# A hybrid attention layer on eight cores: K projected before V, scores as fp32 quarters, weighing last

### Which function is being tuned?

```python
def reference(x, norm_gain, w_in, b_forget, q_norm_a, k_norm_a, q_norm_b, k_norm_b, sinks, rel_bias_table, w_out):
    # x: (1, 1024, 1024) f32; w_in: 1024 x 3336; 8 heads of 64 in each of the groups A and B
    h = rms_norm(x, norm_gain)
    qa, ka, va, ga, qb, kb, vb, gb, fb = split(h @ w_in)
    # A: window of 128 keys, 2 kv heads, learned sinks, T5 relative bias
    qa, ka = rms_norm(qa, q_norm_a), rms_norm(ka, k_norm_a)      # per head
    s = qa . ka / 8 + bias;  p = exp(s - m) / (sum(exp(s - m)) + exp(sink - m));  ya = p . va
    # B: causal over all 1024 keys, with cumulative log forget gates c
    qb, kb = rms_norm(qb, q_norm_b), rms_norm(kb, k_norm_b)      # per head
    c = cumsum(log_sigmoid(fb + b_forget))
    s = qb . kb / 8 + c_t - c_s, masked to s <= t;  yb = softmax(s) . vb
    y = concat(ya * silu(ga), yb * silu(gb))
    return x + y @ w_out
```

### Which lines change?

The first projection makes K and the forget columns; V's tiles V0 to V7 come later, between the own projections and the attention steps, and are scaled when they leave PSUM. K tiles are copied to SBUF and squared there, their 1/root is made for four tiles at a time as exp(-0.5 ln), GpSimd scales them, and they are transposed once into plain fp32 (no hi and lo). The scores of group B are plain fp32 matmuls with 64 rows (one head) and 64 columns (one chunk), so each takes a quarter of the array; one step handles a head pair with both chunks, in 6 matmuls of 512 columns. Group A's scores take the same form. The weighing of all four pairs stands after the last projection, followed by the output projection, column piece by column piece. Gates use tanh in place of the sigmoid; square roots are gone. The lo parts of the output weights go from GpSimd to VectorE, and the second half of the output weights loads into the place of the used keys.

```diff
-CHUNKS = ["V", "K", "SM", "QA", "QB", "GA", "GB", "WO0", "WO1"]
-SLOT = {"V": 0, "K": 1, "SM": 0, "QA": 0, "QB": 0, "GA": 0, "GB": 0, "WO0": 0, "WO1": 1}
-BEFORE = {"SM": "V", "QA": "SM", "QB": "QA", "GA": "QB", "GB": "GA", "WO0": "GB", "WO1": "K"}
+CHUNKS = ["KF", "V", "SM", "QB", "QA", "GA", "GB", "WO0", "WO1"]
+SLOT = {"KF": 0, "V": 1, "SM": 0, "QB": 0, "QA": 0, "GA": 0, "GB": 0, "WO0": 1, "WO1": 0}
+BEFORE = {"SM": "KF", "QB": "SM", "QA": "QB", "GA": "QA", "GB": "GA", "WO0": "V", "WO1": "GB"}
...
-            pool.wait_ge(s_proj, proj_no("SM"))
-            nc.gpsimd.memset(qa_diag[:, :, :, :], 0.0).then_inc(s_qaz, 1)
+            def norm_keys(t):
+                pool.wait_ge(s_rs, t // 4 + 1)
+                pool.wait_ge(s_kd, t + 1)
+                tile = k_b[:, t, :].rearrange("p (g d) -> p g d", d=HD)
+                nc.gpsimd.tensor_tensor(tile, tile, rs_of(f"K{t}").unsqueeze(2).to_broadcast([P, NH, HD]),
+                                        ALU.mult).then_inc(s_kk, 1)
+
+            gain_own(LOW)
+            gain_own(HIGH)
+            gain_own(REV)
+            for t in range(NT):
+                norm_keys(t)
 
             pool.wait_ge(s_spread, 64)
-            before = prob_a[:, :, 0, 0:CHUNK]
...
-            def mask_c(i):
-                p, u = UNITS[i]
-                pool.wait_ge(s_cin[i], 32)
-                mask = mask_high if u else mask_low
-                nc.gpsimd.tensor_tensor(c_keys(p, u), c_keys(p, u), mask[:, :, :], ALU.add).then_inc(s_cm, 1)
-
-            def split_out_lo(chunk):
-                for pair in range(4):
-                    ks, s = slice(2 * pair, 2 * pair + 2), SLOT[chunk]
-                    pool.wait_ge(s_whi, split_no(chunk, pair))
-                    nc.gpsimd.tensor_tensor(w_lo[s][:, ks, :], w_raw[:, ks, :], f32(w_hi[s][:, ks, :]),
-                                            ALU.subtract).then_inc(s_wolo, 1)
-
...
-            def scale_v(t):
-                act.wait_ge(s_xr, 1)
-                act.wait_ge(s_vd, t + 1)
-                act.wait_ge(s_va, t + 1)
-                nc.scalar.activation(v_b[:, t, :], v_b[:, t, :], ACT.Copy, scale=x_r[:, t:t + 1]).then_inc(s_vr, 1)
-
...
+            def rstd_keys(group):
+
+                act.wait_ge(s_ve, group + 1)
+                nc.scalar.activation(key_heads(ln, group), key_heads(ss, group), ACT.Ln).then_inc(s_ln, 1)
+                act.wait_ge(s_ln, group + 1)
+                nc.scalar.activation(key_heads(rs, group), key_heads(ln, group), ACT.Exp, scale=-0.5).then_inc(s_rs, 1)
...
-
-            for n in range(NH):
-                act.wait_ge(s_La, n + 1)
-                pr = prob_a[:, n // 2, n % 2, :]
-                nc.scalar.activation(pr, pr, ACT.Exp, scale=-1.0, bias=mx_a[:, n:n + 1],
-                                     accum_out=den_a[:, n:n + 1]).then_inc(s_Ea, 1)
-            act.wait_ge(s_as, 1)
-            nc.scalar.activation(es_a, es_a, ACT.Exp).then_inc(s_ae, 1)
+            split_hi("GA", [3])
+            store_v(3)
+            store_low(0)
+            store_last(0)
+            exp_a()
+            nc.scalar.preload_act_table_set("exp_and_others")
+            tanh_gate(0, gate_a)
+            exp_scores(1, 0)
+            exp_scores(1, 1)
             split_hi("GB", range(2))
-            store_turned("QB")
-            act.wait_ge(s_cw, 16)
-            sigmoid(0, "GA", sig)
+            store_probs_a()
+            store_v(4)
+            store_low(1)
+            store_last(1)
+            exp_scores(2, 0)
+            exp_scores(2, 1)
...
+            split_hi("WO0", range(3))
+            store_v(7)
+            split_hi("WO0", [3])
             store_y_hi(0)
-            store_turned("K7")
-            nc.scalar.activation(warm, x_r[:, 0:1], ACT.Exp)
-            exp_scores(1)
-            for s in range(2, NH + 3):
-                if 3 <= s < NH + 2:
-                    store_probs(s - 2)
-                if s < NH:
-                    exp_scores(s)
-                if 4 <= s < 8:
-                    split_hi("WO1", [s - 4])
-                if s in GATE_STEPS:
-                    store_gate_T(GATE_STEPS.index(s) + 1)
-                if s in Y_STEPS:
-                    store_y_hi(Y_STEPS.index(s) + 1)
-            store_y_hi(4)
+            tanh_gate(1, gate_b)
+            split_hi("WO1", range(2))
+            store_gate_T(1)
+            store_y_hi(1)
+            store_y_hi(2)
+            split_hi("WO1", range(2, 4))
...
+            scale_dens_b()
+            store_middle(3)
+            split_lo("WO0", range(4))
             store_y_lo(0)
-            scale_gate(0)
-            scale_gate(1)
-            for s in range(3, NH + 3):
-
-                if s < NH - 1:
-                    bias_scores(s)
-                if s - 2 < NH and UNITS[s - 2][1]:
-                    store_probs(s - 2)
-                if s == NH - 1:
-                    bias_scores(s)
-                if s <= NH:
-                    scale_gate(s - 1)
-                if s in Y_STEPS:
-                    store_y_lo(Y_STEPS.index(s) + 1)
-                if UNITS[s - 3][1]:
-                    store_weighed(s - 3)
-            store_y_lo(4)
+            set_gate(1, gate_b, rd_b, (s_rd, 4 * NP + 1))
+            split_lo("WO1", range(2))
+            weighed_b(1)
+            weighed_b(2)
+            store_y_lo(1)
+            store_y_lo(2)
+            split_lo("WO1", range(2, 4))
             dve.wait_ge(s_res, 16)
...
+            def scores(p):
+
+                pe.wait_ge(*turned_read("QB"))
+                pe.wait_ge(*turned_read("K7"))
+                if p == 0:
+                    pe.wait_ge(s_crow, 1)
+                elif p == 1:
+                    pe.wait_ge(s_L, unit_no(0, 1))
+                    pe.wait_ge(s_La, NH)
+                else:
+                    pe.wait_ge(s_L, unit_no(p - 1, 1))
+                for u in range(2):
+                    for r in range(2):
+                        mm = nc.tensor.matmul(score_bank(u)[seat(r, u), 0, :], qbT[half_rows(r), p, half_rows(u)],
+                                              kT[half_rows(r), 0:4, p, :], start=True, stop=True)
+                mm.then_inc(s_S, 1)
+                for r in range(2):
+                    mm = nc.tensor.matmul(score_bank(1)[seat(r, 1), 1, :], qbT[half_rows(r), p, half_rows(1)],
+                                          kT[half_rows(r), 4:8, p, :], start=True, stop=True)
+                mm.then_inc(s_S, 1)
+
+            def turn_probs(p, parts):
+                for part_name in parts:
+                    u, part, name = {"L": (0, 0), "H": (1, 0), "J": (1, 1)}[part_name] + (f"{part_name}{p}",)
+                    pe.wait_ge(s_E, unit_no(p, u))
+                    into_turn_bank(name)
+                    for k in range(4):
+                        last = turn(turned(name)[:, k, :], prob_b(p, u)[:, part, k * P:(k + 1) * P])
+                    last.then_inc(s_T, 1)
+
+            def scores_a():
+                pe.wait_ge(*turned_read("QA"))
+                pe.wait_ge(s_L, unit_no(0, 1))
+                for p in range(NP):
+                    for u in range(2):
+                        for r in range(2):
+                            mm = nc.tensor.matmul(ps[seat(r, u), HIGH_BANK + u, p * P:(p + 1) * P],
+                                                  qaT[half_rows(r), p, half_rows(u)], kTa[half_rows(r), u, :],
+                                                  start=True, stop=True)
+                mm.then_inc(s_Sa, 1)
...
+            def out_part(i, k):
+                b, cols_o = O_PIECES[i]
+                if k == 0:
+                    pe.wait_ge(s_L, unit_no(3, 1))
+                chunk = f"WO{b}"
+                if i < 2 and k % 2 == 0:
+                    pe.wait_ge(s_wlo, split_no(chunk, k // 2))
+                if i == 0:
+                    pe.wait_ge(s_ylo, [n + 1 for n, pairs in enumerate(Y_PARTS) if pairs.start <= k < pairs.stop][0])
+                s = SLOT[chunk]
+                mm = three(out_piece(i), yT_hi[:, k, :], yT_lo[:, k, :], w_hi[s][:, k, cols_o], w_lo[s][:, k, cols_o],
+                           k == 0, k == NK - 1)
+                if k == NK - 1:
+                    mm.then_inc(s_o, 1)
...
-            pe.wait_ge(s_vd, 6)
+            pe.wait_ge(s_xlo, 2 * NK + 3)
+            turn_normed("K0")
+            turn_normed("K1")
             own("QB")
+            turn_normed("K2")
+            turn_normed("K3")
+            turn_normed("KA")
+            values(2)
+            for t in range(4, NT):
+                turn_normed(f"K{t}")
+            turn_normed("QB")
+            pe.wait_ge(s_kn, kn_no("QB"))
+            own("QA")
+            scores(0)
+            values(3)
             turn_normed("QA")
-            keys(3)
-            turn_normed("K2")
-
-            pe.wait_ge(s_thi, normed_no("QA"))
-            pe.wait_ge(s_crow, 1)
-            pe.wait_ge(s_tbe, 1)
...
+            turn_probs(0, "LH")
```

(233 more changed lines are left out.)

1038 lines of the change are left out of this document (463 added, 575 removed).

### What does the profiler show before the change?

One profiled execution on the slowest core, in us unless ns is written; L12 is line 12 of the kernel. 1 busy time (PEld: TensorE's weight loads), 2 busy tenths in 40 slices (PEclk: granted clock), 3 DMA queues, 4 the chain that ended last, 5 costly groups with the idle time before them and its releaser, 6 DMA issues.

```text
span 187.5 us, 3193 instructions; the slowest of 8 cores (183.0 to 187.5 us)
## 1 busy us (share of the span) xinstructions
PE 173.9 (93%) x1206; PEld 152.7 (81%) x1206; DVE 118.1 (63%) x229; ACT 115.2 (61%) x204; POOL 55.5 (30%) x35
## 2 busy tenths in 40 slices
PE   7499999999999999999999998869999699979991
PEld 7399999999999897888787786747888568869881
DVE  0277379679799715897808857996025587657302
ACT  4277599800585468575419799943499789961200
POOL 4940000059300002000050412770449902854000
PEclk9858999999999999999999999999999999999998
DMA  6899999960033491454992885949104770030003
GB/s 98 185 293 287 217 274 291 312 233 1 5 106 120 136 252 63 154 229 105 103 329 102 270 294 170 264 138 285 37 0 116 224 223 0 3 112 3 0 0 114
DMA packets 12446, 28.82 MB, mean 154 GB/s; under 512 B 1320, under 2 KB 3856, under 8 KB 11152
## 3 DMA queue, kind: packets, MB, share of 16 engines
q1 hardware_dynamic: 12432, 28.64, 52.9%
HBM read 28.07 MB, written 0.56 MB: 153 GB/s over the span
## 4 chain that ended last, share of the span: by engine, by line
PE 52%; ACT 15%; DMA 11%; DVE 11%; issue 6%; SPq 2%; DVEq 0%; ACTq 0%
PE ps L1128 26%; PE ps L1075 6%; PE ps L1077 5%; PE ps L1076 5%; ACT w_hi L502 5%; DMA w_raw<-w_main_in 5%; DVE w_lo L794 5%; DMA vf_raw<-w_vf_in 3%; PE ps L1321 3%; PE ps L1071 3%; DMA toep_rows<-toep_row 3%; DVE small L802 2%; ACT L564 1%; SPq L372 1%; ACT prob_a L638 1%
## 5 line engine op out<-in xcount | busy, mean ns | idle before, releaser
L502 ACT CAST w_hi<-w_raw 128x1024 fp32r<-128x1024 f32 (+1 forms) x32 | 30.3, 987 | 15.0 <-DVE x_sq L788 7.9
L1128 PE MATMUL ps<-vf_hi,hT_hi 128*128 128x256 f32 (+1 forms) x128 | 36.2, 294 | 2.7 <-ACT vf_hi L468 2.7
L1128 PE MATMUL ps<-vf_hi,hT_lo 128*128 128x256 f32 (+1 forms) x128 | 36.0, 292 | 0.0
L1128 PE MATMUL ps<-vf_lo,hT_hi 128*128 128x256 f32 (+1 forms) x128 | 35.9, 292 | 0.0
L794 DVE TENSOR_TENSOR w_lo<-w_raw,w_hi 128x1024 fp32r<-128x1024 f32 (+1 forms) x24 | 28.5, 1229 | 11.2 <-ACT w_hi L502 11.2
L1128 PEld LDWEIGHTS ps<-vf_hi,hT_hi 128*128 128x128 f32 x128 | 24.7, 199 | 2.9 <-ACT vf_hi L468 2.9
L1075 PE MATMUL ps<-w_hi,hT_hi 128*128 128x512 f32 x64 | 25.5, 399 | 0.0
L1077 PE MATMUL ps<-w_hi,hT_lo 128*128 128x512 f32 x64 | 25.0, 391 | 0.0
L1076 PE MATMUL ps<-w_lo,hT_hi 128*128 128x512 f32 x64 | 24.9, 389 | 0.0
L1128 PEld LDWEIGHTS ps<-vf_lo,hT_hi 128*128 128x128 f32 x128 | 24.7, 199 | 0.0
L1128 PEld LDWEIGHTS ps<-vf_hi,hT_lo 128*128 128x128 f32 x128 | 24.6, 198 | 0.0
(11 more groups left out here) (166 smaller groups left out, 355.6 us busy)
## 6 DMA issues: line engine op xcount, KB each, us to landing
w_raw<-w_main_in SPq DMA_DIRECT2D x10, 1024.0 KB, 8.4
xs<-xT_in SPq DMA_DIRECT2D x16, 256.0 KB, 8.3
w_raw<-w_out_in SPq DMA_DIRECT2D x4, 1024.0 KB, 7.7
vf_raw<-w_vf_in SPq DMA_DIRECT2D x8, 260.0 KB, 8.4
h_spare<-c_rows_dram SPq DMA_DIRECT2D x8, 256.0 KB, 8.9
kv_raw<-xqT_in SPq DMA_DIRECT2D x2, 512.0 KB, 13.6
w_raw<-w_sm_in SPq DMA_DIRECT2D x2, 512.0 KB, 4.4
h_spare<-c_rows_dram SPq DMA_DIRECT2D x8, 128.0 KB, 6.4
```

What stands on the lines that cost most here:

```text
L502: nc.scalar.copy(w_hi[SLOT[chunk]][:, ks, 0:c], w_raw[:, ks, 0:c]).then_inc(s_whi, 1)
L1128: mm = nc.tensor.matmul(dst, (hT_hi, hT_hi, hT_lo)[term][:, t, k, :], (vf_hi, vf_lo, vf_hi)[term][:, k, cols_v], start=(k == 0 and term == ...
```

### What were the times without the change?

| | |
|---|---|
| timed, us | 190.29 and 204.13 |
| the profiled execution's own time, us | 189.22 |
| span of the slowest core, us | 187.5 |
| spans of the eight cores, us | 183.0 to 187.5 |
| mean granted TensorE clock of the cores | 0.977 to 1.000 |
| busy: PE / weight loads / VectorE / ScalarE / GpSimd, us | 173.9 / 152.7 / 118.1 / 115.2 / 55.5 |
| 20 to 35 us: PE busy, matmuls (256 and 264 columns) | 15.0 us, 127 |
| 160.66 to 161.74 us: weighing records (x32) | 1.08 us |
| 125 to 135 us: PE busy of 10 | 8.70 us |
| 145 to 155 us: PE busy of 10 | 8.43 us |
| 165 to 175 us: PE busy of 10 | 9.03 us |
| 175 to 188 us: PE busy of 13 | 8.55 us |

### Faster or slower?

The kernel now needs 5.0% less time.

| | before | after |
|---|---|---|
| timed executions, us | 190.29 to 206.06 (10), median 202.6 | 181.26 to 199.6 (11), median 183.4 |
| ratio after / before, 95% interval | | 0.950 (0.943 to 0.957) |
| the profiled execution's own time, us | 189.22 | 181.31 |
| span of the slowest core, us | 187.5 | 179.6 |
| spans of the eight cores, us | 183.0 to 187.5 | 176.0 to 179.6 |

A forecast was written before the change was run, and what follows sets the result against it. TensorE was taken to set the end after the first projection: 189.2 us, plus 1.5 for the scores, minus 6 of waits and refills, gave 184.7, say 185 us, range 178 to 194.

The forecast's parts named there:

- the limiting engine: After the first projection: TensorE sets the end, with 123.2 us between the last pick of rows and the output additions.
- the largest term: TensorE's stretch after the picking of rows: 6 of 11 to 12 us of waits and refills removed.
- the scores: Score matmuls on TensorE: 36 out (8.3 us), 24 fp32 quarters in, taken at 9.8 us, so plus 1.5.
- the tail: End of the kernel: the final store stays as before, no gain counted.
- Waits: TensorE between scores, softmax and transposes: 11 to 12 us of waits and refills, 6 of them removed.
- VectorE's added splits of the output weights: Lo splits taken from GpSimd, about 10 us, should fit beside the last own projection and the weighing.
- V tiles between the attention steps: Attention steps: each gets a V tile of 5.5 us behind it, part of removing 6 us.
- Of the two bounds: Price of the 24 fp32 score quarters: 13 us if overlapping like the similar form, 6.5 if four overlap.
- Root tables leave the path: Square-root tables leave the path, counted with key norms and others among what removes 6 us.
- The rival: Scores: quarters at 0.9 us each, 12 us more, or equal new waits before them; about 197 us; slower 0.19.

### Why was the prediction right, and which steps missed?

185 us was predicted, in a range of 178 to 194; 183.4 was measured, and the kernel is 5% faster (0.943 to 0.957). The 183.4 is the median of all timed executions. The sum itself went from the 189.2 us of the traced execution to 184.7, 4.5 less, and the traced execution of the kernel after took 181.3, 7.9 less. So the direction, the limiting engine and the size of the largest term held, and the range was wide enough; but the gain was forecast at little over half of its size, because two terms of the sum were off, the scores and the tail.

**The main cause.** TensorE set the end in both kernels, and its list got shorter and denser. In the mean of the cores the span fell by 7.6 us. Of that, 2.9 are shorter waits; 1.9 a cheaper form of B's scores; 2.4 less for weighing, transposes, A's scores and output matmuls; 1.3 a shorter tail. Start and projections gave back 0.9. The 2.4 are read as smaller handover costs, since these matmuls now stand in longer runs (A's scores also have another form); no run shows it. That waits for normed keys are the largest part is shown from the other side: leaving the keys' norm out of the kernel before shortened it, from the picking of the core's own rows to the last matmul, by 3.9 us (122.9 to 119.0).

**Waits: right.** The prediction counted 11 to 12 us of waits and refills and let 6 of them go. Measured: 2.9 of waits and 2.4 of refills, 5.3 in all. With the handovers of B's scores, which the prediction counts among the refills (36 matmuls at 0.23 us are 8.3, measured were 9.4), it is 6.4. The waits that went were mostly those of TensorE for normed keys. The 2.9 are a balance: new waits of about 3 us came, for ScalarE's copies of turned keys and q out of PSUM. Before, each K tile had its square, sum, root, reciprocal and scaling between its projection and its transposes. The last of them had only eight transposes and one small score unit beside it, 1.5 us in all, and TensorE stood idle for another 1.5, as this row of PE's timeline of the kernel before shows:

```profile
149.23 0.66 PE L1071 MATMUL ps<-ident,kn 128*128 128x128 f32 x4 [1.50 <-DVE kn L824]
```

With that norm left out of the kernel before, TensorE's waits fell from 6.1 to 2.2 us. In the kernel after, keys come first, have all other projections behind them, and are normed in two groups of four; waits for normed rows are 0.3 us on the slowest core. VectorE's added splits of the output weights fitted in, as predicted: no wait of TensorE for them shows.

Timed, these waits may weigh more than the trace shows. Without the keys' norm the kernel before took 183.8 and 184.9 us beside 192.7 and 193.1 with it, 8.6 us less, nearly the gain of the whole change. In two other traces with the norm in its old place, waits of 2.7 and 2.8 us for normed keys were followed by a granted clock of 0.50, or 512-column matmuls 0.43 us apart in place of 0.23. How often that happens, and so its share, is not shown.

**V tiles between the attention steps: right, and undervalued.** The prediction gave each attention step a V tile of 5.5 us behind it. With V3 to V7 moved ahead of the first scores, the changed kernel took 14 us more on the two cores that lost least (mean span 193.0 in place of 178.7) and 17 on cores 0 to 3 together, and on those two cores waits rose from 3.2 to about 19 us. The kernel before got by with few waits there; its units were interleaved, with weighing and output parts as filler. The new order puts the weighing at the end and needs the V tiles in its place. So this order probably isn't a gain of its own over the old one, but what keeps the other gains; weighing at the end was not tried by itself.

**The scores: missed in sign.** The prediction priced a quarter from a row with four half-width products, took a value between two overlaps, and got 1.5 us more than before. Measured were 1.9 us less: 7.5 in place of 9.4, or 0.8 less against the 8.3 that the sum took for the old matmuls without their handovers. Four quarters together take 0.92 us and the last two of a step 0.95, so a head pair costs 1.9 us, where 9 fp32r matmuls of 512 columns cost 2.1 and their handovers more. With the two chunks of a head forced into the same quarter, four took 1.77 us and the mean span grew by 3.8 us. Of the two bounds it gave, 6.5 and 13 us, the lower, for four overlapping quarters, was the one to take; the measured 7.5 is above it because two of the six matmuls of a step have no others beside them.

**The tail: missed.** The prediction left the final store at its old cost. With the pieces done one by one only the last 256 columns have their addition and store behind the last matmul: 2.7 us in place of 4.0. With all pieces finished at once in the changed kernel the tail was 4.1 us; with the pieces one by one in the kernel before it was 2.8.

**Root tables leave the path: mostly wrong.** The prediction counted them among what removes its 6 us. The kernel before had twelve table loads of 1.28 us, the one after has two. (The Trainium skill, "ScalarE: Activation LUTs", What ACT_TABLE_LOAD costs, gives about 1,283 ns for the load itself; the trace agrees with 1.28 us.) The kernel before with one load instead of twelve took 0.990 of its time (0.986 to 0.994), and TensorE's waits only fell from 6.1 to 5.7 us. Exponentials and logarithms had to be added for it, so the price of the loads alone is not measured.

**The rival, quarters that hardly overlap at 0.9 us each, or new waits of that size (12 us) before the first scores:** 0.9 was the right price, but for four of them together, not for each. Of the new waits of about 3 us, some 2 stood before the first scores.

What stays open: how much of the saved key waits comes from the shorter chain and how much from lighter lists on ScalarE and VectorE, since leaving out the norm changed both; how much of them the new order alone would have saved, since no run moved the keys first and left the rest; and the split of the 2.4 us of handovers, which was read from start distances and not tried by itself. With one execution each, waits ahead of the attention vary by about 1 us between executions of the same code, so the 2.9 us are good to about that.

### What carries over to other kernels?

When one engine is full, sort the projections by the length of what hangs behind them: first the product with norm, transposes and softmax to follow, last the one that needs only a copy (V), and spend it tile by tile where the engine would otherwise wait. Here the second half of this was tested by a run, the first half only as part of the whole change. Products with 64 rows and 64 columns belong in different quarters; check it by the start distance, since four in 0.92 us are what makes plain fp32 cheaper here than a three-term split. Finish output pieces one after the other, so that only the smallest one's addition and store stand behind the last matmul.

### What did the runs show of the hardware that was not expected?

- fp32 matmuls of 64 x 64 x 512 in four different quarters took 0.92 us together, in two quarters two by two 1.77 us, and a lone pair in two quarters 0.95.
- A wait of 4.66 us within 6 us of little work was followed by a granted clock of 0.50 for the next stretch, in which a 512-column matmul took 0.43 us in place of 0.23. Waits of up to 1.7 us between the projections of the two kernels left the clock at 1.00 there.
- ScalarE's busy time fell by 17 us with the whole change; eleven table loads of 1.28 us fewer, against some added exponentials and logarithms, bought 1% at most.
